# Two transformer blocks with routed experts on one core: two pairs of experts combined as one unit, and expert weights in loads of 2 MB

### What is the reference?

```python
# D_MODEL 1024, 64 experts of width 256, TOP_K 6, one shared expert
scores = sigmoid(xf @ w_router)                      # 256 x 64
expert_idx = top 6 of scores + b_router, within the 4 best of 8 groups
gate = scores of those / their sum * 2.5
for every expert e, for the tokens xb that chose it, with their gates g:
    hb = silu(xb @ w_exp_gate[e]) * (xb @ w_exp_up[e])      # 1024 -> 256
    y  = (hb @ w_exp_down[e]) * g[:, None]                  # 256 -> 1024
routed = sum of y over the experts of each token
shared = (silu(xf @ w_sh_gate) * (xf @ w_sh_up)) @ w_sh_down
x = x + gate_f * (shared + routed);  out = rms_norm(x, g_final)
```

### What does the change do?

Pairs 1 to 26 are joined to 13 units of two neighbouring pairs; pair 0 and pairs 27 to 31 remain units of their own. In a unit, each pair's rows for one half of the tokens take one half of an expert's 64 partitions, and the odd and even pair in it are swapped (`swapped`), so that the rows of both pairs for token half `m` fill 128 partitions. One selector of 128 by 128 per token half then serves both pairs, and the combine is four plain fp32 products for a unit in place of eight fp32r products for each pair. The gate of a row is no longer multiplied in before the down product (`gated`) but when the rows are read out of PSUM (`rows_left`, `rows_right`, in four slices of 32 partitions each). The weights of a pair's two experts are stored side by side, 16 KB a partition, and loaded by one 2 MB load for gate, one for up and one for down, into nine places of 2 MB. The router weights and the shared expert's down weights get places of their own.

```diff
-NE = 19
+NE = 9
 NP = 32
+UNITS = [(0,)] + [(2 * q + 1, 2 * q + 2) for q in range(13)] + [(27,), (28,), (29,), (30,), (31,)]
+NU = len(UNITS)
...
-        ht3 = place("ht3", [128, 8, 256], at=X1 + 16 * K)
+        ht3 = place("ht3", [128, 8, 256], at=gbuf_at)
...
-        last_ring = range(nloads - NS, nloads)
-        in_ring = [X0 + 8192 * (i % NS) for i in last_ring]
-        place_at = [X1 + 82 * K, X1 + 24 * K, X1, X1 + 40 * K, X1 + 32 * K, X1 + 58 * K, X1 + 66 * K, X1 + 74 * K, MR, *in_ring,
-                    X0 + 72 * K, X0 + 80 * K, X1 + 8 * K, gbuf_at, X1 + 16 * K]
-        assert len(place_at) == NE
-        first_of = {name: pieces[blocks[name][0]][0] for name in ("g3", "of0", "wp0", "wp1")}
-        early = {first_of["g3"]: (0,), first_of["of0"]: (1,), first_of["wp0"]: (2, 3), first_of["wp1"]: (4, 5, 6, 7)}
+        def ring_pair(i):
+            assert i % NS < NS - 1
+            return X0 + 8192 * (i % NS)
+        place_at = [X1 + 32 * K, X1 + 58 * K, X1 + 16 * K, ring_pair(nloads - 5), X0 + 32 * K, ring_pair(nloads - 2),
+                    X0 + 72 * K, X1, X1 + 74 * K]
+        assert len(place_at) == NE and (nloads - 3) % NS == NS - 1 and (nloads - 2) % NS == 0
+        first_of = {name: pieces[blocks[name][0]][0] for name in ("g3", "wp0", "wp1")}
+        early = {first_of["g3"]: "shared", first_of["wp0"]: 0, first_of["wp1"]: 1}
...
+        for i in range(NP):
+            load2(("g", i), D["w_exp_gate_2"][i])
+            load2(("u", i), D["w_exp_up_2"][i])
+            if i:
+                load2(("d", i - 1), D["w_exp_down_2"][i - 1])
+        load2(("d", NP - 1), D["w_exp_down_2"][NP - 1][:, 0:2048])
...
+        unit_of = {i: u for u, pairs in enumerate(UNITS) for i in pairs}
+        first_of_unit = {pairs[0]: u for u, pairs in enumerate(UNITS)}
+        last_of_unit = {pairs[-1]: u for u, pairs in enumerate(UNITS)}
+        def grouped(i):
+            return len(UNITS[unit_of[i]]) == 2
+        def swapped(i):
+            return i % 4 // 2
+        def combined(u):
+            return 2 * u + 2
+        def row_gate(u, m):
+            return gslot[:, 2 * (u % 4) + m:2 * (u % 4) + m + 1]
+        def quarters(i):
+            return [(slice(32 * t, 32 * t + 32), (t + swapped(i)) % 2) for t in range(4)]
...
+                elif i == 2:
+                    w.wait_ge(pe_aux.sem, pe_aux.at[("mT2", 1, 4)])
+                elif i == 3:
+                    freed(nloads - 4)
                 elif i == 4:
-                    w.wait_ge(pe_aux.sem, pe_aux.at[("o2", 7)])
-                elif i in (5, 6, 7):
-                    w.wait_ge(pe_aux.sem, pe_aux.at[("omT", 1, 0)])
+                    w.wait_ge(mac, quarter_done(nq - 1))
+                    freed(nloads - 3)
+                elif i in (5, 6):
+                    w.wait_ge(pe_w, 2 * npieces)
+                elif i == 7:
+                    w.wait_ge(sq2_a, 4)
                 elif i == 8:
-                    w.wait_ge(mac, quarter_done(nq - 1))
-                elif i in (14, 15):
-                    w.wait_ge(pe_w, 2 * npieces)
-                elif i == NE - 3:
-                    w.wait_ge(sq2_a, 4)
-                elif i == NE - 2:
-                    w.wait_ge(*evacuated("wp1", 1))
-                    w.wait_ge(gate_out, 16)
-                elif i == NE - 1:
-                    w.wait_ge(pe_aux.sem, pe_aux.at[("sh", 1)])
-                    w.wait_ge(h_out, 16)
+                    w.wait_ge(pe_aux.sem, pe_aux.at["router"])
...
+            for i in range(NE, len(loads2)):
                 load_expert(i)
-            for q in range(2):
-                e.dma_start(slot2(("d", 62 + q)).rearrange("p (a b) -> p a b", a=2)[:, :, 512:1024],
-                            D["w_exp_down_2"][62 + q][:, :, 512:1024]).then_inc(last_half[q], 16)
+            e.dma_start(slot2(("d", NP - 1))[:, 2048:4096], D["w_exp_down_2"][NP - 1][:, 2048:4096]).then_inc(last_half, 16)
             for j in range(NE):
                 w.wait_ge(slot2_sem[j], 16 * ((len(loads2) - 1 - j) // NE + 1))
-            for q in range(2):
-                w.wait_ge(last_half[q], 16)
+            w.wait_ge(last_half, 16)
...
-            def turn_p(i):
-                b = take(("p", i))
+            def turn_p(u):
+                b = take(("p", u))
                 wait_read("rT", "gT")
-                w.wait_ge(two_set, i + 1)
-                taken(mm(b[:, :], two[:, i % 2, :], rgt[:, :, :].rearrange("p a t -> p (a t)"), True, True))
+                w.wait_ge(two_set, u + 1)
+                if len(UNITS[u]) == 1:
+                    taken(mm(b[:, :], two[u % 2][:, 0, :], rgt[:, :, :].rearrange("p a t -> p (a t)"), True, True))
+                else:
+                    for m in range(2):
+                        x = mm(b[:, 256 * m:256 * m + 256], two[u % 2][:, m, :], rgt[:, :, tok(m)], True, True)
+                    taken(x)
...
+            def combine_unit(u):
+                for i in UNITS[u]:
+                    wait_read(("p", u), ("d", i, 0), ("d", i, 1))
+                for m in range(2):
+                    for c in range(2):
+                        x = onto(4 + 2 * m + c, ppt_plain[:, u % 4, tok(m)], yy_plain[:, m, half(c)], False, True)
+                    x.then_inc(comb, 1)
...
+            def rows_left(i):
+                u = unit_of[i]
+                aux_done(("d", i, 0))
+                w.wait_ge(*read(("p", u)))
+                w.wait_ge(comb, combined(u - 1))
+                for s, m in quarters(i):
+                    x = act(yy_plain[s, m, half(0)], bank(("d", i, 0))[s, :], ACT.Copy, scale=row_gate(u, m)[s, :])
+                x.then_inc(aux_a.sem, 1)
...
+                if len(UNITS[u]) == 2:
+                    for m in range(2):
+                        x = tsc(ppt_plain[:, u % 4, tok(m)], b[:, 256 * m:256 * m + 128], SLOT, None, ALU.is_equal, None)
+                    mine(x)
+                    wait_mine()
+                    for m in range(2):
+                        g = b[:, 256 * m + 128:256 * m + 256]
+                        x = e.scalar_tensor_tensor(out=g, in0=g, scalar=1.0, in1=ppt_plain[:, u % 4, tok(m)], op0=ALU.mult,
+                                                   op1=ALU.mult, accum_out=row_gate(u, m))
+                    x.then_inc(aux_p.sem, 1)
+                    return
...
             def gated(i):
                 w.wait_ge(silu_a, 2 + i + 1)
-                w.wait_ge(*read(("p", i)))
                 if i:
                     aux_done(("h", i - 1))
-                stt(hh[:, 1, :], bank(("gu", i))[:, 256:512], gslot[:, i % 3:i % 3 + 1], hh[:, 0, :], ALU.mult,
-                    ALU.mult).then_inc(aux_v.sem, 1)
+                tt(hh[:, 1, :], bank(("gu", i))[:, 256:512], hh[:, 0, :], ALU.mult).then_inc(aux_v.sem, 1)
...
+            def rows_right(i):
+                u = unit_of[i]
+                aux_done(("d", i, 1))
+                w.wait_ge(*read(("p", u)))
+                w.wait_ge(comb, combined(u - 1))
+                for s, m in quarters(i):
+                    x = tsc(yy_plain[s, m, half(1)], bank(("d", i, 1))[s, :], row_gate(u, m)[s, :], None, ALU.mult, None)
+                x.then_inc(aux_v.sem, 1)
...
+    def by_pairs(W):
+        return W.reshape(NP, 2, 128, 2048).swapaxes(1, 2).reshape(NP, 128, 4096)
...
-        "w_exp_gate_2": I["w_exp_gate_2"][0], "w_exp_up_2": I["w_exp_up_2"][0],
-        "w_exp_down_2": deep(I["w_exp_down_2"][0]), "w_sh_down_2": deep(I["w_sh_down_2"][0]),
+        "w_exp_gate_2": by_pairs(I["w_exp_gate_2"][0]), "w_exp_up_2": by_pairs(I["w_exp_up_2"][0]),
+        "w_exp_down_2": I["w_exp_down_2"][0].reshape(NP, 2, 2, 128, 2, 512).transpose(0, 3, 4, 1, 2, 5).reshape(NP, 128, 4096),
+        "w_sh_down_2": deep(I["w_sh_down_2"][0]).reshape(128, 2048),
```

More of the change, by code:

```diff
@@ L160, in two_blocks @@
         ppt = place("ppt", [128, 4, 256], F32R, at=X1 + 51 * K)
-        two = place("two", [128, 2, 128], F32R, at=X1 + 55 * K)
+        ppt_plain = place("ppt_plain", [128, 4, 256], at=X1 + 51 * K)
+        two = [place("two0", [128, 2, 128], F32R, at=X1 + 55 * K), place("two1", [128, 2, 128], F32R, at=rt_at + 2560)]
         rgt = place("rgt", [128, 2, 256], F32R, at=X1 + 56 * K)
@@ L351, in two_blocks @@
[L351 to L357, removed]
-        for q in range(2):
-            load2(("d", 62 + q), 2, D["w_exp_down_2"][62 + q][:, :, 0:512])
+            loads2.append(src)
+        for i in range(NP):
[3 more added lines that the diff above has]
+                load2(("d", i - 1), D["w_exp_down_2"][i - 1])
@@ L360, in two_blocks, with at_place @@
+        load2(("d", NP - 1), D["w_exp_down_2"][NP - 1][:, 0:2048])
         slot2_sem = [sem(f"slotb{j}") for j in range(NE)]
-        last_half = [sem(f"last_half{q}") for q in range(2)]
+        last_half, shared_in, sd_in = sem("last_half"), sem("shared_in"), sem("sd_in")
+        def at_place(a, n):
+            a = (a - gbuf_at) // 4
+            return slots_all[:, a:a + n]
         def slot2(name):
```

(162 more changed lines are left out.)

85 lines of the change are left out of this document (35 added, 50 removed).

### What does the profiler show before the change?

The page is one execution under the profiler, slowest core; times in us unless marked ns, Lnnn a source line. Parts: engine busy times, 40 slices in busy tenths (PEclk is TensorE's granted clock), DMA queues, the critical chain, the costliest instruction groups (busy, mean ns, idle before and its releaser), DMA issues. The chain is left out here.

```text
span 1028.5 us, 14716 instructions
## 1 busy us (share of the span) xinstructions
PE 1004.4 (98%) x5970; PEld 729.6 (71%) x5970; DVE 554.4 (54%) x1006; ACT 397.2 (39%) x679; POOL 378.0 (37%) x311
## 2 busy tenths in 40 slices
PE   8999999999999899999999999999999999999997
PEld 7878888888887787888877565565656565665653
DVE  4899668877966896766667222222322231222343
ACT  5645777656434663667334111121211120121213
POOL 1299999995993089697000000000000000000000
PEclk9999999999999999999999999999999999999999
DMA  9857666667675386565878899999999999999994
GB/s 332 309 202 256 225 201 236 206 216 285 228 256 194 126 301 221 201 229 187 307 287 334 314 419 420 418 420 418 420 418 420 418 419 420 419 420 419 418 418 179
DMA packets 50741, 322.32 MB, mean 313 GB/s; under 512 B 5713, under 2 KB 5745, under 8 KB 16241
## 3 DMA queue, kind: packets, MB, share of 16 engines
q1 hardware_dynamic: 42544, 291.95, 72.2%
q0 software_dynamic: 7840, 28.90, 8.2%
q10 hardware_dynamic: 288, 0.52, 0.1%
HBM read 319.25 MB, written 2.10 MB: 312 GB/s over the span
## 5 line engine op out<-in xcount | busy, mean ns | idle before, releaser
L923 PE MATMUL ps<-hl,L 128*128 128x512 f32 (+1 forms) x1216 | 331.3, 394 | 5.6 <-DVE L L1828 4.1
L923 PEld LDWEIGHTS ps<-hl,L 128*128 128x128 f32 x1216 | 226.0, 189 | 55.5 <-issue 7.4
L1828 DVE TENSOR_TENSOR rlo<-ring,hl 128x1024 fp32r<-128x1024 f32 (+1 forms) x154 | 220.3, 1449 | 73.0 <-ACT hl L1399 72.3
L923 PE MATMUL ps<-slots_all,xe 128*64 128x256 f32 x2048 | 228.3, 381 | 0.5 <-DVE rt L2636 0.5
L1399 ACT ACTIVATE hl<-ring 128x1024 fp32r<-128x1024 f32 (+1 forms) x154 | 160.3, 1054 | 116.8 <-PE ps L923 108.9
L923 PEld LDWEIGHTS ps<-slots_all,xe 128*64 128x64 f32 x2048 | 144.2, 137 | 75.3 <-issue 5.3
L923 PE MATMUL ps<-rlo,L 128*128 128x512 f32 (+1 forms) x608 | 187.9, 390 | 2.2 <-DVE rlo L1828 2.1
L912 POOL CAST two<-ident 64x128 fp32r<-64x128 f32 x64 | 18.9, 295 | 430.3 <-PE ps L923 428.8
L859 POOL TENSOR_SCALAR mring<-mring,st 128x512 f32<-128x512 f32 x84 | 171.4, 2041 | 1.6
L923 PEld LDWEIGHTS ps<-rlo,L 128*128 128x128 f32 x608 | 114.0, 188 | 27.4 <-DVE rlo L1828 3.9
L861 POOL TENSOR_TENSOR macc<-macc,mring 128x512 f32<-128x512 f32 x84 | 126.3, 1504 | 7.0
(11 more groups left out here) (240 smaller groups left out, 868.9 us busy)
## 6 DMA issues: line engine op xcount, KB each, us to landing
slots_all<-in_w_exp_gate SPq DMA_DIRECT2D x64, 1024.0 KB, 22.7
slots_all<-in_w_exp_up SPq DMA_DIRECT2D x64, 1024.0 KB, 22.5
slots_all<-in_w_exp_down SPq DMA_DIRECT2D x62, 1024.0 KB, 24.3
ring<-in_w_in SPq DMA_DIRECT2D x48, 1024.0 KB, 5.3
mring<-in_w_mod POOLq DMA_DIRECT2D x48, 512.0 KB, 4.2
ring<-in_w_out SPq DMA_DIRECT2D x8, 1024.0 KB, 6.5
ring<-in_w_ple_gate SPq DMA_DIRECT2D x4, 1024.0 KB, 5.4
ring<-in_w_branch_a SPq DMA_DIRECT2D x4, 1024.0 KB, 5.0
```

The costliest lines, as they stand in the source:

```text
L923: return e.matmul(o, l, r, start=start, stop=stop)
L1828: return e.tensor_tensor(o, a, b, op)
```

### How fast was the old version?

| | before |
|---|---|
| median of three runs | 1029.05 us (1026.77 to 1029.87) |
| the profiled execution | 1030.29 us |
| its span in the profile | 1028.5 us |
| TensorE busy (PE) | 1004.4 us, 98% |
| VectorE (DVE), ScalarE (ACT), GpSimd (POOL) busy | 54%, 39%, 37% |
| granted TensorE clock, mean | 0.997 of full speed |
| moved by DMA | 322.32 MB, mean 313 GB/s |
| loads of expert weights | 190 of 1,024 KB and 4 of 512 KB |

### Faster or slower?

The edit cost 0.6% of the run time.

| | before | after |
|---|---|---|
| median | 1029.05 us (1026.77 to 1030.09, 5 runs) | 1034.71 us (1031.56 to 1038.27, 5 runs) |
| ratio, 95% interval | | 1.006 [1.0037, 1.0083] |
| the profiled execution | 1030.29 us | 1038.27 us |
| its span | 1028.5 us | 1036.5 us |
| granted TensorE clock, mean | 0.997 | 0.991 |

A forecast was written before the change was run, and what follows sets the result against it. TensorE and transfers were taken to bound the kernel together. From 1029 us, 3 us for a 0.7% higher rate and a half-microsecond margin gave 1025.5 us, range 1020 to 1033; TensorE alone would end near 1022.

The forecast's parts named there:

- That TensorE and the transfers ended together: From the first experts to the end, both limits run side by side; transfers end near 1013.8 us, with almost no margin.
- TensorE's saving, forecast 6.8 us for 13 units: In combines and selector products of joined pairs: 0.18 us plus 0.34 us, so 0.52 us saved a unit.
- The rate of transfers, forecast 0.7% higher with 1.5% as the better case: Expert loads in half the packets: 0.7% over some 440 us gives 3 us; with 1.5%, TensorE's 1022 us binds.
- VectorE and ScalarE get more and smaller operations, but have time left in these windows: In the expert windows, the added operations on these two engines were given no cost in the sum.
- The way to slower that was named, fewer and larger places: Nine 2 MB places: engines idle longer, products wait for whole loads; 10 us more lull less 5 saved, 1034 us.

### Why was the prediction wrong?

**The main cause.** The kernel is slower because each down product is now read out of PSUM in four operations on 32 partitions, all of one bank on one engine. On VectorE that takes 3.03 us where 0.69 us did before, and once in four pairs the gather of the next pairs' tokens needs that very bank at once. With the same operations dealt out so that each bank is read by two engines, and nothing else changed, the kernel took 1025.19 us instead of 1034.71; with one operation for each read-out, and the sorting of the rows by token half left out, 1021.95 us. The first of these shortened the stretch from the first gate products to the last down products by 457.78 - 447.00 = 10.8 us in the traces. The list of waits says the same: the gathers' weight loads waited 11.7 us for read-outs in the changed kernel, and 1.4 us with the operations dealt out over both engines.

**That TensorE and the transfers ended together: right for the kernel before.** The forecast had them end within a microsecond of each other. In the kernel before, the last load was issued at 994.5 us and landed 19.0 us later, near 1013.5, and the second half of the last down products, which reads it, began at 1013.98. With one operation for each read-out TensorE was fast enough to show the limit: at 1 MB a load it waited for transfers in the last pairs, and the kernel took 1027.3 us; at 2 MB, 1021.95.

**TensorE's saving, forecast 6.8 us for 13 units: right in kind, 1 us low.** A combine of four plain fp32 products took 3.43 us, forecast 3.52, against two of 1.85; with the selector product that a unit saves, forecast at 0.34, that is (3.70 - 3.43 + 0.34) x 13 = 7.9 us. With the clock low at the start in both, the traces give 454.81 us with units of one pair and 447.00 with units of two and the slices dealt out over both engines: 7.8 us.

**The rate of transfers, forecast 0.7% higher with 1.5% as the better case: low.** It rose from 418 to 426 GB/s, 1.9%, and fell back to 419 with the same places filled by loads of 1 MB. The Trainium skill, "DMA: Bandwidth & Descriptors", in "Where 436 GB/s comes from", gives 435 GB/s as the ceiling of 16 ports; all rates here over windows of 50 us lie below it, so the trace agrees. The gain was worth nothing that the runs can tell in the changed kernel, whose transfers ended near 1009 us, some 16 us before its last down products, and 5.3 us where each read-out was one operation.

**The step that failed: "VectorE and ScalarE get more and smaller operations, but have time left in these windows".** The forecast put this at no cost. They had time left, and still have: 17 of 50 us busy on VectorE in the window from 640 us. That share said nothing about the moment at which one bank had to be free. Two things were not priced. A read-out of 32 partitions costs as much as one of 128 (747 ns against 751), so four slices are four times the time. And the gather follows the down products directly, before the change and after it, and takes the bank of the last one as its fourth; VectorE had stood idle for 2.59 us until that product was done, so what held the gather up was the 3.03 us of that read-out itself, and 0.20 us of ScalarE's. In the step's place the runs showed a term of 10.8 us. The Trainium skill says in "VectorE: DVE Perf Modes", in the section on why `tensor_reduce` can't reduce along the partition axis, that the engine streams along the free dimension and each partition is a lane of its own; by that rule a quarter of the partitions saves nothing, and the trace agrees with 747 against 751 ns.

**The way to slower that was named, fewer and larger places: wrong.** It was to leave the transfers idle longer before the first experts, and products waiting for whole loads. From 560 to 570 us the transfers ran at 370 GB/s instead of 107; they had been slower earlier, from 480 to 500 us (53 against 211), but TensorE waited for no load. Splitting the loads again while keeping the nine places changed nothing that can be measured (1036.14 us against 1034.71, with overlapping intervals). This way was priced at 1034 us; that 1034.71 was measured is chance. So is it that the kernel with the operations dealt out over both engines took 1025.19 us, beside a forecast of 1025.5: its sum has other terms, as the next lines show.

**What was not seen at all: some 3 us beside the slices.** With units of one pair the kernel still took 1033.11 us, 0.5% above before, and 3.0 us more in the trace. Of these 1.5 are a fall of the granted clock, which followed a longer idle time of TensorE at the start of the experts, where the first selector product now stands behind the first gate and up products; 0.4 are the later start of the second gate and up products that comes with it. About 1.1 are seven gathers whose weight loads waited 0.17 us each for VectorE's read-out, which now has the gate in it and ends later (read from the trace; no run tested it alone). Put back alone, the order of the first selector product brought the clock to 1.00 in its one trace and no lower median (1034.8 us), so its share in the median is open.

In the traces the change is 3.0 us (start, and gate in the read-out) less 7.8 (units) plus 10.8 (waits for slices), 6.0 us. These are differences between the same four traces, so that they add up to the 5.9 of this stretch proves nothing; what stands beside them are the pieces, 7.9 us saved and 10.3 us less of late weight loads, and the 5.7 us between the medians.

### What carries over to other kernels?

An engine with half its time free can still hold the bottleneck up: ask, for each buffer that it reads, when the next writer wants it and how long the last read takes from the moment the data is there. Cutting a read-out by partitions multiplied its time by the number of pieces here; if it must be cut, deal the pieces of one buffer out over several engines instead of giving each engine a buffer of its own. A faster transfer shows its worth only once nothing else is late, so judge it together with the repair of what is.

### What did the runs show of the hardware?

The operations that read 512 fp32 columns from PSUM took the same time on 32 as on 128 partitions, on VectorE (747 and 751 ns) and on ScalarE (679 and 687 ns). With one core running, one queue of loads moved 418 to 420 GB/s over windows of 50 us with loads of 1 MB (8 KB a partition), and 425 to 428 with loads of 2 MB (16 KB). At the start of the experts TensorE was idle for 1.3 and 0.7 us with 0.4 us of work between; in five of six such profiles the granted clock then fell, in the lowest window of 4 us of each to between 0.57 and 0.75 of full speed (a mean of the two levels, 1.2 and 2.4 GHz), and 64 matmul records took 8.7 to 8.8 us instead of 7.13; in the sixth, with the same idle times, it stayed at 1.00. With idle times of 0.6 and 0.7 us in one profile, and 0.7 and 0.5 in the kernel before, it stayed at 1.00. The Trainium skill, "TensorE: Matmul & The Clock Gate", "What's actually happening", describes this as a gate that passes half the clock when the array has not been busy of late; five of the six profiles agree in kind.
